# The last four weight granules of the output projection taken one token half at a time

### Which function is being tuned?

```python
def _rmsnorm(x, w):
    xf = x.astype(jnp.float32)
    y = xf * lax.rsqrt(jnp.mean(xf * xf, axis=-1, keepdims=True) + RMS_EPS)
    return (y * w.astype(jnp.float32)).astype(x.dtype)
...
        merged = jax.nn.sigmoid(g_a) * br_a + jax.nn.sigmoid(g_b) * br_b
        out = jnp.einsum('bsd,de->bse', merged, w_out[l])
        x = x + _rmsnorm(out, norm_post_w[l])
    return x
```

### What does the change do?

In the last column tile of the output projection, granules 4 to 7 are first multiplied for token half 0 alone, and then all four again for token half 1, in the same two PSUM banks. After the last matmul of half 0 a new semaphore, `half_done`, is raised; `consumed` goes up in the pass of half 1. The sum of squares of the first three column tiles, divided by 2048 and with the epsilon added, is formed ahead of time; one VectorE instruction for each half adds the last tile's share. ScalarE squares, VectorE's weighting, GpSimd's root, VectorE's four results and the four output transfers are then done for half 0 and after it for half 1. Half 0 and two transfers of half 1 go on SyncE's queue, the other two of half 1 on ScalarE's.

```diff
@@ -286,6 +286,7 @@
             sem("s_ready"), sem("w_ready"), sem("wexp_ready"), sem("wmask_ready"), sem("pt_ready"))
         ya_ready = [sem("ya_ready0"), sem("ya_ready1")]
         merged_ready = [sem("merged_ready0"), sem("merged_ready1")]
+        half_done, out_part = sem("half_done"), sem("out_part")
         x2_ready, y_ready = sem("x2_ready"), sem("y_ready")
         pp_read = [sem("pp_read0"), sem("pp_read1")]
         mixed_read = sem("mixed_read")
@@ -343,6 +344,10 @@
         def pp_done(n):
 
             return gran(J["f2o"], n, PP_AT) + 1
+
+        def token_halves_apart(job, n, j):
+
+            return job.name == "out" and isinstance(n, int) and n == job.n - 1 and j >= job.G - HL_SLOTS
 
         def pool_bank(g):
 
@@ -533,11 +538,10 @@
                             if (job.name, n, j) == ("pg", 1, 3):
                                 second_block_constants()
 
-            for n in range(4):
-                for t in range(2):
-                    sp.wait_ge(y_ready, 2 * n + t + 1)
-                    sp.dma_start(out[0, t * P:(t + 1) * P, cols(n)], OUT[:, t, cols(n)]) \
-                        .then_inc(loads["out"], 16)
+            for t, n in ((0, 0), (0, 1), (0, 2), (0, 3), (1, 0), (1, 2)):
+                sp.wait_ge(y_ready, 4 * t + n + 1)
+                sp.dma_start(out[0, t * P:(t + 1) * P, cols(n)], OUT[:, t, cols(n)]) \
+                    .then_inc(loads["out"], 16)
             sp.wait_ge(loads["out"], 16 * 8)
 
 
@@ -589,7 +593,10 @@
                         .then_inc(wmask_ready, 1)
             pool.wait_ge(ho_ms, GH + 1)
             nc.gpsimd.tensor_tensor(hrs[:, :], hms[:, :], half[:, :], ALU.pow).then_inc(ho_rstd, 1)
-            inverse_root(5)
+            for t in range(2):
+                pool.wait_ge(ms_ready, 6 + t)
+                nc.gpsimd.tensor_tensor(rstd[:, 5, t:t + 1], msq[:, 5, t:t + 1], half[:, 0:1], ALU.pow) \
+                    .then_inc(rstd_ready, 1)
 
 
         @block.scalar
@@ -908,12 +915,20 @@
                 else:
                     for n in range(job.n):
                         column_tile(n, n)
-            evacuate(J["out"], 3, 3)
+            for t in range(2):
+                if t == 0:
+                    act.wait_ge(half_done, 1)
+                else:
+                    act.wait_ge(consumed, done(J["out"], 3))
+                squares(SQ["out"] + 6 + t, ssq[:, 5, t, 3:4], acc_of(J["out"], 3)[t][:, :])
+            for n in (1, 3):
+                act.wait_ge(y_ready, 4 + n + 1)
+                act.dma_start(out[0, P:T, cols(n)], OUT[:, 1, cols(n)]).then_inc(loads["out"], 16)
 
 
         @block.tensor
         def _(pe):
-            def product(job, n, j, ns):
+            def product(job, n, j, ns, only=None):
 
                 g = gran(job, n, j)
                 k0, kc = job.gr[j]
@@ -972,14 +987,16 @@
                         if kk == kc - 1:
                             ins.then_inc(consumed, 1)
                         continue
-                    for t in range(2):
+                    for t in range(2) if only is None else (only,):
                         xh = xt_part(job, 0, k)[:, t * P:(t + 1) * P]
                         xl = xt_part(job, 1, k)[:, t * P:(t + 1) * P]
                         nc.tensor.matmul(a[t][:, 0:w], xh, hi, start=first, stop=False)
                         nc.tensor.matmul(a[t][:, 0:w], xh, lo, start=False, stop=False)
                         ins = nc.tensor.matmul(a[t][:, 0:w], xl, hi, start=False, stop=last)
-                    if kk == kc - 1:
+                    if kk == kc - 1 and only != 0:
                         ins.then_inc(consumed, 1)
+                    elif last and only == 0:
+                        ins.then_inc(half_done, 1)
 
             def bank(r, b):
                 if not isinstance(r, int) or r > 0:
@@ -1246,8 +1263,14 @@
             for job in JOBS:
                 def column_tile(n, ns):
                     for j in range(job.G):
-                        product(job, n, j, ns)
+                        if token_halves_apart(job, n, j):
+                            product(job, n, j, ns, 0)
+                        else:
+                            product(job, n, j, ns)
                         after_granule(job, n, j, ns)
+                    for j in range(job.G):
+                        if token_halves_apart(job, n, j):
+                            product(job, n, j, ns, 1)
                 if job.name in LOOPED:
                     column_tile(0, 0)
                     with pe.Fori(0, loop_passes(job)) as i:
@@ -1805,13 +1828,22 @@
                 else:
                     for n in range(job.n):
                         column_tile(n, n)
-            evacuate(J["out"], 3, 3)
-            mean_square(5, SQ["out"] + 8)
-
-            dve.wait_ge(rstd_ready, 6)
+            dve.wait_ge(squared, SQ["out"] + 6)
+            nc.vector.tensor_reduce(msq[:, 6, :], ssq[:, 5, :, 0:3], AX.X, ALU.add).then_inc(out_part, 1)
+            dve.wait_ge(out_part, 1)
+            nc.vector.tensor_scalar(msq[:, 6, :], msq[:, 6, :], 1.0 / D, EPS, ALU.mult, ALU.add) \
+                .then_inc(out_part, 1)
             dve.wait_ge(x2_ready, 8)
-            for n in range(4):
-                for t in range(2):
+            for t in range(2):
+                dve.wait_ge(out_part, 2)
+                dve.wait_ge(squared, SQ["out"] + 7 + t)
+                nc.vector.scalar_tensor_tensor(
+                    out=msq[:, 5, t:t + 1], in0=ssq[:, 5, t, 3:4], scalar=1.0 / D, in1=msq[:, 6, t:t + 1],
+                    op0=ALU.mult, op1=ALU.add).then_inc(ms_ready, 1)
+                nc.vector.tensor_tensor(OUT[:, t, cols(3)], acc_of(J["out"], 3)[t][:, :], npw_bc[:, cols(3)],
+                                        ALU.mult).then_inc(evac[t], 1)
+                dve.wait_ge(rstd_ready, 6 + t)
+                for n in range(4):
                     dve.wait_ge(evac[t], E(J["out"], n))
                     nc.vector.scalar_tensor_tensor(
                         out=OUT[:, t, cols(n)], in0=OUT[:, t, cols(n)], scalar=rstd[:, 5, t:t + 1],
```

### What did one profiled run look like?

The page is one execution under the profiler, slowest core; times in us unless marked ns, Lnnn a source line. Parts: engine busy times, 40 slices in busy tenths (PEclk is TensorE's granted clock), DMA queues, the critical chain, the costliest instruction groups (busy, mean ns, idle before and its releaser), DMA issues.

```text
span 2262.9 us, 27341 instructions
## 1 busy us (share of the span) xinstructions
PE 2243.9 (99%) x10272; PEld 1854.1 (82%) x10272; DVE 1281.8 (57%) x1546; ACT 1053.3 (47%) x1338; POOL 25.9 (1%) x39
## 2 busy tenths in 40 slices
PE   8999999999999999999999999999999999999997
PEld 7788888888888888888888888888888888888886
DVE  5676755555554444555556645777555555545654
ACT  4564444544444334444445644444445545443443
POOL 0000000000000000000000100000000000000000
PEclk9999999999999999999999999999999999999999
DMA  7554466655666666656666656565755556666553
GB/s 259 158 168 119 133 213 190 186 187 186 193 186 189 193 195 190 191 186 187 188 190 212 183 161 181 176 202 169 207 174 166 168 159 196 191 192 211 186 187 102
DMA packets 282805, 413.66 MB, mean 183 GB/s; under 512 B 21021, under 2 KB 145833, under 8 KB 282185
## 3 DMA queue, kind: packets, MB, share of 16 engines
q1 hardware_dynamic: 281978, 408.80, 59.1%
q10 hardware_dynamic: 720, 3.42, 0.4%
HBM read 410.05 MB, written 2.10 MB: 182 GB/s over the span
## 4 chain that ended last, share of the span: by engine, by line
PE 81%; issue 17%; DVE 1%; DMA 0%; ACT 0%; POOL 0%; POOLq 0%; DVEq 0%; SPq 0%; ACTq 0%
PE acc L978 25%; PE acc L980 25%; PE acc L979 25%; PE tp L994 2%; PE mx L1114 1%; PE tp L1125 1%; PE mx L1152 1%; PE mx L1070 0%; PE mx L1147 0%; DVE OUT L1816 0%; DMA H<-in_x 0%; DVE xa_lo L1785 0%; PE acc L969 0%; PE acc L971 0%; PE acc L970 0%
## 5 line engine op out<-in xcount | busy, mean ns | idle before, releaser
L1279 DVE TENSOR_TENSOR w_lo<-raw,w_hi 128x1024 fp32r<-128x1024 f32 (+1 forms) x770 | 940.0, 1224 | 786.3 <-ACT w_hi L607 785.2
L607 ACT CAST w_hi<-raw 128x1024 fp32r<-128x1024 f32 (+1 forms) x770 | 803.8, 1047 | 905.5 <-PE acc L980 895.6
L978 PE MATMUL acc<-w_hi,xa_hi 128*128 128x512 f32 x2240 | 884.5, 395 | 0.0
L980 PE MATMUL acc<-w_hi,xa_lo 128*128 128x512 f32 x2240 | 872.7, 390 | 0.0
L979 PE MATMUL acc<-w_lo,xa_hi 128*128 128x512 f32 x2240 | 872.0, 389 | 0.0
L980 PEld LDWEIGHTS acc<-w_hi,xa_lo 128*128 128x128 f32 x2240 | 420.4, 188 | 88.7
L978 PEld LDWEIGHTS acc<-w_hi,xa_hi 128*128 128x128 f32 x2240 | 420.8, 188 | 87.7 <-issue 3.5
L979 PEld LDWEIGHTS acc<-w_lo,xa_hi 128*128 128x128 f32 x2240 | 420.9, 188 | 85.1 <-issue 1.0
L978 PE MATMUL acc<-w_hi,xb_hi 128*128 128x512 f32 x384 | 150.5, 392 | 0.2 <-DVE w_lo L1279 0.2
L980 PE MATMUL acc<-w_hi,xb_lo 128*128 128x512 f32 x384 | 149.5, 389 | 0.0
L979 PE MATMUL acc<-w_lo,xb_hi 128*128 128x512 f32 x384 | 149.4, 389 | 0.0
(11 more groups left out here) (242 smaller groups left out, 1101.0 us busy)
## 6 DMA issues: line engine op xcount, KB each, us to landing
raw<-in_w_in SPq DMA_DIRECT2D x192, 512.0 KB, 4.1
raw<-in_ffn_w_in SPq DMA_DIRECT2D x352, 256.0 KB, 2.9
raw<-in_gla_w_in SPq DMA_DIRECT2D x96, 512.0 KB, 4.0
raw<-in_ffn_w_out SPq DMA_DIRECT2D x88, 512.0 KB, 3.6
raw<-in_w_in SPq DMA_DIRECT2D x128, 256.0 KB, 3.0
raw<-in_gla_w_out SPq DMA_DIRECT2D x32, 512.0 KB, 4.2
raw<-in_ple_w_gate SPq DMA_DIRECT2D x32, 512.0 KB, 4.2
raw<-in_w_proj_mlstm SPq DMA_DIRECT2D x32, 512.0 KB, 4.1
```

Of the source, the lines that this page charges most:

```text
L607: nc.scalar.copy(w_hi[:, hl, 0:kc * job.w], raw[:, slot, 0:kc * job.w]).then_inc(hi_ready, 1)
L978: nc.tensor.matmul(a[t][:, 0:w], xh, hi, start=first, stop=False)
L980: ins = nc.tensor.matmul(a[t][:, 0:w], xl, hi, start=False, stop=last)
L1279: nc.vector.tensor_tensor(w_lo[:, hl, 0:kc * job.w], raw[:, slot, 0:kc * job.w], w_hi[:, hl, 0:kc * job.w].bitcast(F32), ALU.subtract) \
```

### How fast was the old version?

| what | value |
|---|---|
| device time, median of 3 runs | 2264.53 us (2264.08 to 2264.61) |
| device time of the profiled execution | 2264.66 us |
| its span | 2262.9 us |
| TensorE matmul busy | 2243.9 us (99%) |
| VectorE busy | 1281.8 us (57%) |
| ScalarE busy | 1053.3 us (47%) |
| mean granted TensorE clock | 0.998 |
| matmuls of the output projection and the like, mean of one | 389 to 395 ns |

### What was expected?

TensorE, never idle in the output projection, fixes the last matmul's end; only the 11.6 us serial tail can shrink. Savings of 1.4 + 2.7 + 0.1 = 4.2 us (0.19%) gave 2260.3 us, range 2259.5 to 2261.4.

### Faster or slower?

The edit hardly moved the run time (-0.18%).

With the change the kernel took 2260.45 us (median of 15 runs, 2260.14 to 2262.28), against 2264.53 us before (15 runs, 2264.08 to 2266.25): 4.08 us or 0.18% less, a ratio of 0.9982 with a 95% interval of 0.9974 to 0.9989. A few executions of the kernels here, of all but one, lie 1 to 2 us above the rest; what their profiles show is told at the end.

The account below looks back on a forecast made before the run.

Parts of the forecast that it names:

- The last matmul as a fixed point: Output projection: TensorE is never idle, so its last matmul still ends at 2251.29 us; the new order causes no stall.
- The forecast's way to a slower kernel: Second pass stalls the supply: three granules each 1.36 us late cost 4.1, ScalarE's transfer lands later; about 2265 us.
- Half 0 hidden: Half 0 is complete 5.4 us before the last matmul; its results end near 2250.6 us, hidden behind the matmuls.
- The wait from the last matmul to the first result that needs it: Behind the last matmul, half 1's first result starts at 2253.1 us in place of 2254.54: 1.4 us saved.
- Four results less: In the tail on VectorE, four results in place of eight save 4 x 0.67 = 2.7 us.
- The transfers: At the end, the last transfer keeps its 2.5 us; fewer transfers ahead of it may give 0.1 to 0.4 us.

### Why was the prediction right, and where its terms were off?

The forecast was 2260.3 us, a gain of 4.2 us or 0.19%, in a range of 2259.5 to 2261.4, with "within 0.2%" as the likeliest class. Measured were 2260.45 us, 4.08 us or 0.18% less.

**The main cause.** The kernel ended in a serial tail of 11.6 us behind the last matmul: squares, mean, root, eight results and eight transfers of 256 KB. By finishing token half 0's last tile 5.4 us before half 1's, the change lets one half's arithmetic and transfers run behind matmuls that TensorE has to do anyway. The tail is now 7.2 us, 4.4 us shorter; 4.1 us of that show in the device time, and the last paragraph tells of the rest. With the old matmul order alone put back, the time was 2263.88 us; with the new order kept but the root and the results of both halves made together, it was 2263.06 us. So neither part brings much by itself (0.8 us for working half by half behind the old order, 1.6 for the new order with half 0's squares and weighting early, each with the sums made ahead and the second queue still in it, and neither clear of nothing by its interval), and both together bring 4.1.

**The last matmul as a fixed point: held.** The forecast said that the end of the matmuls would not move, since only their order changes and the supply of weights, one granule every 2.72 us, runs ahead of the first pass. ScalarE's wait for a free slot was 1.67 us before and after. The last granule's low part was ready at 2242.55 us, and the first pass started on that granule at 2244.07. The last matmul ended at 2251.03 us against 2251.29, and that small distance was already there 60 us into the execution, far ahead of the change. The forecast's way to a slower kernel, 2265 us by a TensorE that waits for weights in the split passes and transfers on ScalarE's queue that land half a microsecond later, did not occur; those transfers took 2.3 us like SyncE's.

**Half 0 hidden: held.** Half 0 was forecast to be complete at 2245.9 and its results at 2250.6; the trace shows 2245.6 and 2250.0. The terms that the forecast named for this stretch (0.7, 0.2, 0.7 and four times 0.67) end at 2250.2 and not at 2250.6; as the stretch is hidden, that slip changed nothing. The kernel with only two granules taken by half, at 2261.29 us, shows that the lead can be too short: with 2.7 us of it half 0's results still occupied VectorE when half 1's squares came, and the time was 0.84 us longer (0.81 by the tails).

**The wait from the last matmul to the first result that needs it: the saving was under-sized.** The forecast took 1.4 us off it; it was 1.59 (3.25 to 1.66 us). It priced the root at the 0.70 us of two columns, and a root of one column took 0.55. It also left out VectorE's weighting of half 1, which has to be done before the results: 0.69 us beside the root, over at 2252.63 us where the root was over at 2252.65. The two are level, so by these rows a root still faster would have moved the first result by hardly anything.

**Four results less: held.** 2.7 us were forecast, 2.65 measured.

**The transfers: right in size, and more hung on them than the forecast said.** The forecast kept a transfer's 2.5 us and gave 0.1 us (up to 0.4) for fewer transfers ahead of the last one; from the last result to the end, 0.20 us were saved. It did not say how much depends on the transfers of half 0 having left. With these held back until the first result of half 1, VectorE ended just as early, and the kernel took 2263.49 us: 3.0 of the 4.1 us were gone (2.9 by the tails, 10.07 against 7.17). That is the same tail as when the results of both halves were made together (10.12 us). Before, VectorE made a result every 0.67 us and 256 KB at 380 GB/s take 0.69, so the two resources were nearly level, and the kernel that relieved VectorE alone, the one with the transfers held back, kept about 1.1 us of the gain. The second queue, from which the forecast took no gain, is worth nothing: with all eight transfers on one queue the kernel took 2260.41 us. The Trainium skill says the same (DMA: Bandwidth & Descriptors, section "Issuing engines are not separate DMA queues"): transfers run on the same 16 engines whichever engine issues them, and a second issuer only saves issue time. The trace agrees: an issue took SyncE 0.33 us and a result came every 0.67, so there was no issue time to save.

**The sum.** The terms in the trace add up to 4.44 us, not 4.2, so the forecast was low by a quarter of a microsecond in the tail. The medians show 4.08, because device time minus span grew from 1.76 to 2.16 us in the profiled executions. That part lies outside the trace. It was 2.1 to 2.2 us in the five kernels that made the results half by half, and 1.76 and 1.83 us in the two that made them tile by tile; why is left open. The close hit in the total is thus in part luck: the tail was forecast 0.24 us too long, and 0.4 us outside it were not forecast at all.

### What carries over to other kernels?

When the last engine to finish is followed by a serial tail that handles several independent parts, reorder the last work of that engine so that one part is complete early, and let that part go through all its stages, down to the transfers, before the other comes. The lead has to keep the shared engine free by the time the other part needs it. Here a part took 4.4 us from its last matmul to its fourth result, and the other part's squares were there 0.8 us behind the last matmul, so 3.6 us of lead is an estimate of what is needed; 5.4 was enough and 2.7 was not. Doing only the split of the tail or only the reordering gained 0.8 and 1.6 us of 4.1. Look at arithmetic and outgoing bytes separately: where the two rates are level, both have to be moved off the end, and a second issuing queue doesn't help if the issue isn't what is waited for.

### What did the runs show of the hardware?

In three of the seven profiled executions (of the kernels with the old matmul order, with half 0's transfers held back and with two granules taken by half; 2265.28, 2264.87 and 2262.76 us) the last matmul ended at 2252.45 to 2252.63 us, in the four others at 2251.03 to 2251.29. The difference goes with TensorE's clock near the start. In the run with the old matmul order, stretches of 2 us from 12 to 18 us (busy us and number of instructions of PE, PEld, DVE, ACT and POOL, then the granted clock, the share of DMA and GB/s):

```profile
12.00:14.00 2.00, 0.26 (x2) 0.22 (x3) 2.00 (x6) 2.00 (x6) 0.00 (x0) 0.89 0.98 337
14.00:16.00 2.00, 2.00 (x11) 1.65 (x10) 2.00 (x7) 2.00 (x6) 0.00 (x0) 0.50 1.05 401
16.00:18.00 2.00, 2.00 (x16) 1.75 (x15) 2.00 (x5) 2.00 (x6) 0.00 (x0) 0.76 1.05 405
```

The same stretches of the changed kernel:

```profile
12.00:14.00 2.00, 0.20 (x2) 0.19 (x3) 2.00 (x5) 2.00 (x6) 0.00 (x0) 1.00 1.01 371
14.00:16.00 2.00, 2.00 (x20) 1.90 (x19) 2.00 (x6) 2.00 (x6) 0.00 (x0) 1.00 1.05 407
16.00:18.00 2.00, 2.00 (x20) 1.91 (x18) 2.00 (x5) 2.00 (x6) 0.00 (x0) 1.00 1.06 396
```

TensorE is nearly idle from 12 to 14 us in both (0.26 and 0.20 us busy), waiting for VectorE's low part of the first weights until 13.74 and 13.80 us. In the one the granted clock then fell to 0.50 (1.2 GHz) and 11 matmuls ran in 2 us; in the other it stayed at 1.00 (2.4 GHz) and 20 ran. The other two executions with a late last matmul show 0.50 in the same stretch too, and the four others 1.00. The distance is all there soon after: the same pair of ScalarE's roundings starts at 32.23 us in the one and at 30.80 in the other, 1.43 us apart, and the last matmuls end 1.42 us apart. The seven kernels differ only in the last column tile of the output projection and behind it; why the clock fell in three of them is not shown. For the executions without a profile it is not shown that they came out later for the same reason. So a change of a few microseconds is best read from the end of the last matmul on, in each execution by itself.

The Trainium skill (TensorE: Matmul & The Clock Gate, section "Part 1: The HAM clock gate") says of a kernel's start that the number of matmuls which run at the lower clock differs between runs of one kernel. The traces here show such a difference a little later, behind the wait at 12 to 14 us.
